# Reordering the hand-over from attention to the expert gathers: first tile ahead of the second, U rows two groups ahead of V rows

**Profile.** How to read it: one execution, slowest core, us unless ns; L and a number is a source line. 1 busy time by engine, 2 the same in 40 slices (tenths; PEclk the granted TensorE clock), 3 DMA queues, 4 the chain that set the end, 5 groups by cost and what they waited for, 6 DMA issues and landing times.

```text
span 1109.5 us, 11288 instructions
## 1 busy us (share of the span) xinstructions
PE 976.7 (88%) x3307; PEld 527.5 (48%) x3307; DVE 658.1 (59%) x1547; ACT 326.1 (29%) x816; POOL 523.6 (47%) x578
## 2 busy tenths in 40 slices
PE   3999999999998788777869989879798998699998
PEld 3858655864543233222325534334353443355654
DVE  5957776985764864765675675567445554332142
ACT  4113232222221211111053634412254440144161
POOL 1210011667777777777656645656564573100000
PEclk9999999999999789998889999999899999899999
DMA  9998855999999999999999999999999998894760
GB/s 340 322 386 324 312 196 175 376 380 404 409 409 411 412 413 411 412 414 410 398 412 409 411 406 406 402 410 398 411 410 406 408 390 329 315 342 136 276 228 19
DMA packets 142040, 394.90 MB, mean 356 GB/s; under 512 B 16744, under 2 KB 23456, under 8 KB 141856
## 3 DMA queue, kind: packets, MB, share of 16 engines
q0 software_dynamic: 75392, 274.86, 62.9%
q1 hardware_dynamic: 64224, 118.61, 29.5%
q10 hardware_dynamic: 2368, 0.76, 0.3%
HBM read 393.15 MB, written 1.05 MB: 355 GB/s over the span
## 4 chain that ended last, share of the span: by engine, by line
PE 52%; DMA 30%; POOL 6%; issue 5%; DVE 4%; ACT 2%; SPq 0%; DVEq 0%; POOLq 0%; ACTq 0%
DMA wring<-in_peer_u,ids 18%; PE bank L1777 17%; PE bank L1825 12%; PE bank L1508 8%; DMA wring<-in_peer_v,ids 4%; POOL wring L998 4%; DMA wring<-in_ada_w 3%; PE bank L1585 3%; PE bank L1846 2%; DMA R<-in_w_in 2%; DMA R<-in_peer_u,ids 2%; PE bank L1498 1%; DMA last_row<-in_peer_v,ids 1%; DVE wring L2389 1%; POOL R L998 1%
## 5 line engine op out<-in xcount | busy, mean ns | idle before, releaser
L2389 DVE CUSTOM_DVE_ANT_0 wring<-wring,bank 128x1024 f32<-128x1024 f32 x224 | 273.2, 1220 | 223.6 <-DMA wring<-in_peer_u,ids 220.5
L998 POOL DMA_INDIRECT wring<-in_peer_v,ids x224 | 211.8, 946 | 154.8 <-PE bank L1777 78.2
L1777 PE MATMUL bank<-wring,R 128*128 128x512 f32 x496 | 241.7, 632 | 42.6 <-ACT R L1266 34.7
L998 POOL DMA_INDIRECT wring<-in_peer_u,ids x224 | 215.3, 961 | 76.0 <-issue 57.9
L1777 PE MATMUL bank<-wring,modb 128*128 128x512 f32 x384 | 182.6, 615 | 26.1 <-DMA wring<-in_peer_v,ids 15.2
L1777 PEld LDWEIGHTS bank<-wring,R 128*128 128x128 f32 x496 | 95.8, 200 | 168.6 <-issue 142.6
L1777 PEld LDWEIGHTS bank<-wring,modb 128*128 128x128 f32 x384 | 70.9, 194 | 117.2 <-issue 85.3
L1051 POOL TENSOR_SCALAR small<-small 128x1 f32<-128x1 f32 (+3 forms) x13 | 2.5, 193 | 212.5 <-ACTq L1347 118.7
L1825 PE MATMUL bank<-R,hT 128*128 128x512 f32 (+1 forms) x192 | 90.4, 597 | 5.5 <-DMA R<-in_w_in 5.5
L1825 PE MATMUL bank<-wring,hT 128*128 128x512 f32 (+1 forms) x192 | 83.6, 587 | 0.0
L1259 ACT ACTIVATE small<-small 128x8 f32<-128x8 f32 x32 | 6.7, 209 | 230.9 <-DVE small L2389 230.9
(11 more groups left out here) (387 smaller groups left out, 1247.4 us busy)
## 6 DMA issues: line engine op xcount, KB each, us to landing
wring<-in_w_in SPq DMA_DIRECT2D x14, 2048.0 KB, 14.5
wring<-in_ada_w SPq DMA_DIRECT2D x8, 2048.0 KB, 14.1
R<-in_w_in SPq DMA_DIRECT2D x8, 2048.0 KB, 19.7
wring<-in_w_out SPq DMA_DIRECT2D x6, 2048.0 KB, 10.7
wring<-in_ada_w SPq DMA_DIRECT2D x8, 1024.0 KB, 15.3
R<-in_w_out SPq DMA_DIRECT2D x4, 2048.0 KB, 19.8
wring<-in_peer_wq SPq DMA_DIRECT2D x2, 2048.0 KB, 10.4
wring<-in_peer_u,ids POOLq DMA_INDIRECT x224, 13.2
```

The source lines that it names most:

```text
L998: pool.indirect_dma_start(dst, None, table, bass.IndirectOffsetOnAxis(index, 0)).then_inc(landed, 16)
L1777: last = pe.matmul(pb[half][:, :], diag[b][:, s, :], v_place(n, b, s)[:, half * 512:(half + 1) * 512], start=False, stop=last_row, skip_gr ...
L2389: dve.tensor_tensor_reduce(row, row, h_psum(t), 1.0, 0.0, ALU.mult, ALU.add, a8[:, b, s:s + 1]).then_inc(u_free, 1)
```

**Timings so far.**

| | us |
|---|---|
| median of three runs | 1110.46 |
| lowest to highest | 1109.51 to 1113.84 |
| the profiled execution's own time | 1111.61 |
| its span in the trace | 1109.5 |
| TensorE busy (matmuls) | 976.7 (88%) |
| VectorE busy | 658.1 (59%) |
| GpSimd busy | 523.6 (47%) |
| ScalarE busy | 326.1 (29%) |
| gathers' queue, share of 16 DMA engines | 62.9% |

**Reference program.**

```python
y = jnp.concatenate([rmsnorm(merge(o_na), out_norm_na_g[l]), rmsnorm(merge(o_dil), out_norm_dil_g[l])], axis=-1) @ w_out[l]
x = x + g1 * y
h2 = rmsnorm(x, norm2_g[l]) * (1.0 + sc2) + sh2
x = x + g2 * peer(h2, peer_wq[l], peer_subkeys[l], peer_u[l], peer_v[l])

def peer(h, wq, subkeys, u_tab, v_tab):
    q = (hf @ wq).reshape(T, PEER_HEADS, 2, PEER_DKEY // 2)
    sc = jnp.einsum('thpd,pnd->thpn', q, subkeys)
    top_v, top_i = lax.top_k(sc, PEER_TOPK)          # 16 of 128, twice per head
    best_v, best_j = lax.top_k(cand_v, PEER_TOPK)    # 16 of the 256 sums
    ids, gates = ..., jax.nn.softmax(best_v, axis=-1)
    ub = jnp.take(u_tab, ib, axis=0)                 # U rows
    a = jnp.einsum('td,ted->te', xb, ub)
    w = gb * jax.nn.gelu(a, approximate=False)
    vb = jnp.take(v_tab, ib, axis=0)                 # V rows
    return jnp.einsum('te,ted->td', w, vb)
```

**Patch.** Up to the first gather the jobs of tile 0 come first: the first-part products of tile 1 are formed after tile 0's projection is complete, and tile 1's second-part products after tile 0's first scores. Tile 1's gating is placed in VectorE's list behind the choice of the first eight experts and inside the choice of the next eight, its norm behind that; GpSimd computes tile 1's inverse root in the middle of the first eight gathers. The sum of the last modulation weights is split around tile 0's gating. In the gathers, GpSimd issues all of U group 1 first, then V rows of group n beside U rows of group n + 2 for n < 6, V rows alone for n = 6, and the old order after that. The choice for the second pair of heads begins three rows later and takes two steps per row for three rows.

```diff
--- before.py
+++ after.py
@@ -172,24 +172,22 @@
         if h == 12:
             out.append(("oT", 0))
         if h >= NH:
-            out.append(("half", 0, h - NH, 0))
-    return out + [("half", 1, t, 0) for t in range(NT)]
+            out.append(("half", h - NH, 0, 0))
+    return out
 
 
 def y_schedule():
 
 
-    out = [("ada", 10), ("oT", 1)]
-    for t in range(NT):
-        out += [("half", ch, t, 1) for ch in range(2)]
-        if t == 0:
-            out += [("skT", 0), ("ada", 11)]
-    return out
+    out = [("ada", 10), ("oT", 1)] + [("half", ch, 0, 1) for ch in range(2)] + [("half", ch, 1, 0) for ch in range(2)]
+    return out + [("hT", 0), ("ada", 11), ("skT", 0)]
 
 
 def router_schedule():
 
-    return [("q0", 0, 0), ("q0", 0, 1), ("s0", 0), ("q0", 1, 0), ("q0", 1, 1), ("hT", 1), ("s0", 1), ("first", 1), ("pq", 1, 0), ("pq", 1, 1), ("sc", 0, 1), ("pq", 2, 0)]
+    out = [("q0", 0, 0), ("q0", 0, 1), ("s0", 0), ("half", 0, 1, 1), ("half", 1, 1, 1)]
+    out += [("q0", 1, 0), ("q0", 1, 1), ("s0", 1), ("hT", 1), ("first", 1), ("pq", 1, 0), ("pq", 1, 1)]
+    return out + [("sc", 0, 1), ("pq", 2, 0)]
 
 
 def late_router():
@@ -412,10 +410,15 @@
                 b.plan(("oT", t, job[1]), 6 + t)
         elif job[0] == "skT":
             b.plan(("skT",))
-    b.next, b.width = 0, 4
-    for g in range(2):
-        b.plan(("hT", 0, g))
+        elif job[0] == "half" and job[3] == 0:
+            b.plan(("y", job[1], job[2]), 4 + job[1])
+        elif job[0] == "hT":
+            b.next, b.width = 0, 4
+            for g in range(2):
+                b.plan(("hT", 0, g))
     for job in router_schedule():
+        if job[0] == "half":
+            continue
         if job[0] == "hT":
             for g in range(2):
                 b.plan(("hT", 1, g), 6 + g)
@@ -1029,15 +1032,21 @@
             def piece(k):
 
                 for n in range(k * GPP, (k + 1) * GPP):
-                    ahead = n + 1
-                    if ahead == 1:
+                    if n == 0:
                         pool.wait_ge(first_head_ready, 2)
+                        for s in range(GROUP):
+                            u_rows(1, s)
+                    ahead = {DEEP - 2: None}.get(n, n + 2 if n < DEEP - 2 else n + 1)
                     if ahead == 2:
                         pool.wait_ge(ids_ready, 1)
-                    if ahead < NG and ahead % GPP == 0:
+                    if ahead is not None and ahead < NG and ahead % GPP == 0:
                         pool.wait_ge(ids_ready, ahead // GPP + 1)
                     for s in range(GROUP):
-                        if ahead < NG:
+                        if ahead is None or n < DEEP - 2:
+                            v_rows(n, s)
+                            if ahead is not None:
+                                u_rows(ahead, s)
+                        elif ahead < NG:
                             u_rows(ahead, s)
                             v_rows(n, s)
                         else:
@@ -1060,8 +1069,7 @@
                 inverse_rms(g + 1, (ss[:, 2 * g:2 * g + 2], rstd[:, 2 * g:2 * g + 2], 512))
             pool.wait_ge(gain_folded, 1)
             load_gains(pool, 0, first_gains2_landed)
-            for t in range(NT):
-                inverse_rms(3 + t, (ss[:, t:t + 1], rstd[:, t:t + 1], D))
+            inverse_rms(3, (ss[:, 0:1], rstd[:, 0:1], D))
 
             pool.wait_ge(first_head_ready, 1)
 
@@ -1069,6 +1077,8 @@
                 if s % (GROUP // 2) == 0:
                     await_full(pool, ("y", s // (GROUP // 2), 1))
                 u_rows(0, s, first=True)
+                if s == GROUP // 2:
+                    inverse_rms(4, (ss[:, 1:2], rstd[:, 1:2], D))
             for k in range(PIECES):
                 piece(k)
 
@@ -1196,8 +1206,8 @@
                 act.wait_ge(heads_ready, g + 1)
                 squares([hrow[:, t, g * 512:(g + 1) * 512] for t in range(NT)], [2 * g, 2 * g + 1])
 
-            def evac_oT(g):
-                for t in range(NT):
+            def evac_oT(g, tiles=range(NT)):
+                for t in tiles:
                     pb = await_full(act, ("oT", t, g))
                     columns = backwards(quad(pb[:, :])) if g == 0 else quad(pb[:, :])
                     free(act.activation(hT[:, 4 * g:4 * g + 4, t * P:(t + 1) * P], columns, ACT.Copy), ("oT", t, g))
@@ -1232,8 +1242,9 @@
                 elif kind == "oT":
                     evac_oT(0)
             norm_heads(1)
+            evac_oT(1, [0])
             ada_out(10)
-            evac_oT(1)
+            evac_oT(1, [1])
             def rows_to_psum(t):
 
                 act.wait_ge(rows_ready, 3 * NT + t + 1)
@@ -1241,12 +1252,13 @@
                     pb = claim(act, ("h", t, half))
                     full(act.activation(pb[:, :], hrow[:, t, half * 512:(half + 1) * 512], ACT.Copy), ("h", t, half))
 
-            for t in range(NT):
+            def norm_rows(t):
                 act.wait_ge(x_ready, t + 1)
                 squares([xrow[:, t, :]], [t])
-                if t == 0:
-                    ada_out(11)
-                    evac_T("hT", None, [0])
+
+            norm_rows(0)
+            evac_T("hT", None, [0])
+            ada_out(11)
 
             def exponentials_of_gates(k):
                 act.wait_ge(softmax_shift, k + 1)
@@ -1288,6 +1300,9 @@
             for job in router_schedule():
                 if job[0] == "hT":
                     evac_T("hT", None, [1])
+                elif job[0] == "half":
+                    if job[1] == 1:
+                        norm_rows(1)
                 elif job[0] == "q0":
                     if job[2] == 1:
                         h = job[1]
@@ -1685,8 +1700,10 @@
                     transpose_heads(1)
                 elif job[0] == "skT":
                     transpose_subkeys()
+                elif job[0] == "hT":
+                    transpose_tile("hT", 0, 3 * NT)
                 else:
-                    output_half(job[1], job[2], 1)
+                    output_half(job[1], job[2], job[3])
 
             def head_queries(h, i):
 
@@ -1752,10 +1769,11 @@
                 else:
                     queries(job)
 
-            transpose_tile("hT", 0, 3 * NT)
             for job in router_schedule():
                 if job[0] == "q0":
                     head_queries(job[1], job[2])
+                elif job[0] == "half":
+                    output_half(job[1], job[2], job[3])
                 elif job[0] == "s0":
                     head_scores(job[1])
                 elif job[0] == "first":
@@ -2227,7 +2245,6 @@
                 drained(dve, ("ada", i))
             fold_gain(4, 1)
             dve.sem_inc(gain_folded, 1)
-            sum_ada(11)
 
             def modulated(t):
 
@@ -2236,13 +2253,14 @@
                 chain.link(dve.scalar_tensor_tensor(hrow[:, t, :], xrow[:, t, :], rstd[:, t:t + 1], modb[:, 4, :], ALU.mult, ALU.mult))
                 dve.tensor_tensor(hrow[:, t, :], hrow[:, t, :], modb[:, 3, :], ALU.add).then_inc(rows_ready, 1)
 
-            for t in range(NT):
-                for ch in range(2):
-                    add_gated(("y", ch, t), 2, ch, t, x_ready if ch == 1 else None)
-                if t == 0:
-                    pb = await_full(dve, ("skT",))
-                    free(dve.tensor_copy(skT[:, :, :].rearrange("p a b -> p (a b)"), pb[:, 0:2 * P]), ("skT",))
-                modulated(t)
+            sum_ada(11, range(0, 4))
+            add_gated(("y", 0, 0), 2, 0, 0)
+            sum_ada(11, range(4, 6))
+            add_gated(("y", 1, 0), 2, 1, 0, x_ready)
+            sum_ada(11, range(6, KD))
+            modulated(0)
+            pb = await_full(dve, ("skT",))
+            free(dve.tensor_copy(skT[:, :, :].rearrange("p a b -> p (a b)"), pb[:, 0:2 * P]), ("skT",))
 
 
             def steps_done():
@@ -2352,6 +2370,8 @@
                 v0, v1 = top_v[:, 0, 0, :], top_v[:, 0, 1, :]
                 for part in (3, 4, 5):
                     choose(0, part, 0, 1)
+                chain.wait()
+                add_gated(("y", 1, 1), 2, 1, 1, x_ready)
                 chain.step(dve.match_replace(sums, best_v[:, 0, 0:GROUP], sums, -3.0e38))
                 chain.wait()
                 chain.step(dve.tensor_copy(corner[:, 0:GROUP, 0:GROUP], sums.rearrange("p (a b) -> p a b", a=GROUP)))
@@ -2365,7 +2385,9 @@
                     choose(0, part, 0, 1, GROUP, TOPK)
 
             first_eight()
+            add_gated(("y", 0, 1), 2, 0, 1)
             other_eight()
+            modulated(1)
             dve.memset(zeros, 0.0).then_inc(zeros_set, 1)
             await_full(dve, ("ada", 11))
             chain.wait()
@@ -2419,9 +2441,12 @@
                             weights(n - 1, (b + 1) % 2)
                         if next_piece:
                             i = b * GROUP + s - (GROUP if first else 0)
-                            if first and i == 0:
+                            if first and i == 3:
```

(5 more changed lines are left out.)

**After the run.** Run time went up by 0.92%.

The changed kernel takes 1121.51 us (median of four runs, 1120.48 to 1123.34) against 1110.58 us before (median of four): ratio 1.0092, 95% interval 1.0075 to 1.0108, so slower by about 10 us. The profiled execution took 1120.48 us and its span is 1118.7 us, against 1111.61 and 1109.5 us before.

A forecast was written before the change was run, and what follows sets the result against it. Bound by a TensorE and VectorE chain up to the first gather, then by transfers; 5 us earlier, minus 5 for the load, minus 1 for the norm step, plus 2, gave about 1 us faster: 1109.5 us, range 1103 to 1115.

The forecast's parts named there:

- Time saved ahead of the first gather, about 5 us: Before the gathers: second tile's products leave the first chain; first gather issued at 191 instead of 196.47 us.
- Little of it reaches the end: Among the gathers: the fourth queries' 2 MB load, until now in idle transfers before them, costs its 5 us there.
- GpSimd's step for the second tile's norm, forecast at 1 us: Among the gathers: the norm step placed there takes 1 us off the gain.
- U rows of the second group wait for one product each, and the load fills the gaps: Second-group U rows: waits near 2 us where an issue takes 1.2, some 5 us of gaps, filled by the 2 MB load.
- The sum, "about 1 us faster": Whole kernel: 5 us earlier, minus 5 for the load, minus 1 for the norm step, plus 2.
- the second tile's lateness on TensorE: TensorE: the second tile's queries come 7 us later, and late products might hold back V slots.
- The strongest way to the other side: TensorE, full from 260 to 300 us: late products hold back V slots, gathers stall, 1116 us; slower at all: 0.15.

**Why the prediction was wrong.**

It forecast 1109.5 us, 1103 to 1115, most likely within 0.5% of before; the kernel took 1121.51 us, 0.92% more.

- *Time saved ahead of the first gather, about 5 us: right.* The first gather is issued at 189.39 instead of 196.47 us, and at 191.24 and 191.33 us in two other executions with the same tile order.
- *Little of it reaches the end, since the 2 MB load of the last query weights moves from the idle time before the gathers to a place among them: right.* The load is issued at 200.36 instead of 191.21 us, and from 185 to 220 us both kernels moved 10.1 MB, so by then the 7 us were worth nothing. VectorE's first product was only 1.6 us earlier, and GpSimd's step for the second tile's norm, forecast at 1 us, held the sixth gather back by 2.2 us (issued 3.46 us after the fifth, where 1.25 us is usual).
- *U rows of the second group wait for one product each, and the load fills the gaps: right.* GpSimd waited about 1 us before six of these eight rows, and still the transfers ran at 404 GB/s from 205 to 210 us. With the new gather order put into the kernel before, where the load is early, it waited so before four of them, the transfers ran at 346 instead of 372 GB/s from 220 to 240 us, and the kernel took 1112.98 us, 0.17% (1.9 us) more than before.
- *The sum, "about 1 us faster": this step failed, by a term that was left out.* The prediction followed the second tile's lateness on TensorE (its first queries started at 203.19 instead of 196.91 us, as forecast) only to the V places (the buffers of the gathered V rows), and not through ScalarE's list. There the gelu of the first group of eight U rows stands behind the copies of the second tile's queries and scores out of PSUM, and moved from 222.08 to 230.20 us. VectorE can't go on with the second group's products without it, so it stood still for 8.36 us, and the places of U rows that the new gather order asks for came free that much later. The transfers fell from 372 to 186 GB/s between 220 and 240 us, 3.7 MB short, or 9 us at 410 GB/s.
- *The strongest way to the other side, late queries on TensorE that hold back V places, with 1116 us: the cause was named, the path and the price were not.* In the changed kernel no V row up to 250 us waited for a place; GpSimd's long wait there, 7.47 us, was a U row's for VectorE's product.

The main cause of the slower time is thus that the second tile's queries and scores, now later on TensorE, stand ahead of the first gelu in ScalarE's list, which runs in order, and that VectorE waits for this gelu. This is shown: with that one gelu moved ahead of the copies, and all else as changed, the kernel took 1114.46 us, 1.0031 of before against 1.0092. It gives back some 6.8 of the 10.2 us (0.0092 less 0.0031, times 1111). The new gather order is ruled out as the larger part: put into the kernel before, it costs 1.9 us. But it decides where the late queries strike. With the new tile order and the old gathers the kernel took 1119.98 us, 8.7 us more than before, and there the first V row waited 9.20 us for the same queries while the late gelu held up no U row. That moving the gelu would help there too was not tried.

Of the 3.4 us that are left with the gelu moved no part is shown by a run of its own. The trace of that kernel, an execution 1.3 us slower against before than the runs as a whole, lacks 4.0 us of transfers; VectorE still waits 2.01 us in it for the gates' exponentials (behind another copy in ScalarE's list) and 3.36 us for the second tile's scores. The forecast was 1 us faster, so beside the gelu some 4 us of the sum stay open.

**What to carry to other kernels.**

When work of a second tile is put off in favour of the first, look in every engine's in-order list for what stands behind the put-off work: a small step of the first tile (here a 0.21 us gelu) can inherit the whole delay. And before counting an earlier start as a gain, add up the bytes that the transfer-bound stage has moved by some later time. Here a load that used to fill the idle time came among the gathers, and after a start 7 us earlier both kernels had moved the same 10.1 MB by 220 us.

**What was not expected of the hardware.**

TensorE ran slower just where it had become late. While it waited 4.28 us for the second tile's rows it did nothing, and the granted clock afterwards was 0.52 of full speed, so near the lower of its two levels, 1.2 of 2.4 GHz (the third number from the right, ahead of DMA share and GB/s; busy time by stretch of the changed kernel):

```profile
196.00:200.00 4.00, 0.06 (x1) 0.00 (x0) 3.23 (x5) 1.39 (x3) 2.43 (x3) 1.00 0.91 332
200.00:205.00 5.00, 3.77 (x16) 3.40 (x17) 4.84 (x18) 1.19 (x2) 3.44 (x4) 0.52 0.88 310
205.00:210.00 5.00, 5.00 (x38) 5.00 (x37) 4.93 (x15) 0.00 (x0) 2.23 (x3) 0.79 1.03 404
```

The 64 query matmuls took 9.22 us instead of 7.38 us, and the eight transposes ahead of them 1.97 instead of 1.04 us: 2.8 of the 8.1 us by which the gelu came later. What a steady clock there would save of the kernel's time was not tried. The Trainium skill, "TensorE: Matmul & The Clock Gate", section "Part 1: The HAM clock gate", says that the clock has two levels and falls to the lower one, 1.2 GHz, when the engine idles; the 0.52 after the wait agrees.

The clock also fell in some executions and not in others, after the same work. Ahead of the run of 32 projection matmuls TensorE waits 1.56 us and does eight transposes in all three executions traced with the new tile order. From 164 to 167 us the granted clock was then 1.00 in the changed kernel, and 0.50 in the one with the gelu earlier and in the one with the tile order alone. The run in the trace of the gelu earlier, to be laid beside the first line after the change (163.59 us, 14.00 us long):

```profile
163.75 15.70 PE L1600 MATMUL bank<-wring,hT 128*128 128x512 f32 x32
```

The 32 matmuls took 14.00, 15.70 and 15.69 us, and this makes 1.7 of the 1.9 us by which the first gather comes later in the last two. What decides it, these traces don't show.

The switch from exponential to gelu costs ScalarE 1.28 us, and 1.30 us pass from its start (228.90) to the gelu's (230.20), with no gap between the copy before it and the load. The Trainium skill, "ScalarE: Activation LUTs", section "What ACT_TABLE_LOAD costs", gives 1283 ns for the load, which agrees, and 2.66 us with a drain; the drain doesn't show here, and the measurement decides.
